# An order of work for a fused decoder layer: denser attention pairs, seven rounded weight tiles, an earlier log-sum-exp

### Which function is being tuned?

```python
h = x * (1.0 + scale) + shift                      # adaLN, from the conditioning vector c
proj = h @ w_in + b_in                             # 1024 -> 8704: q, k, v, z_attn, u_x, g_b, g_c, z_conv, g_mix_a, g_mix_b
# attention: three groups of 4 heads, head width 64, windows 128, 512, 2048 with dilation 1, 4, 16, ALiBi bias
for (window, dilation) in ((128, 1), (512, 4), (2048, 16)):
    o_g, lse_g = dilated_window_attention(q, k, v, window, dilation, slopes)
mix_w = softmax(stack(lses), axis=0)               # over the groups
o_attn = sum_over_groups(mix_w * o)
y_attn = (o_attn * silu(z_attn)) @ w_proj_attn
conv = depthwise_causal_conv3(g_c * u_x)
y_conv = (g_b * conv * silu(z_conv)) @ w_proj_conv
merged = sigmoid(g_mix_a) * y_attn + sigmoid(g_mix_b) * y_conv
x = layer_norm(alpha * x + gate * (merged @ w_out + b_out), ln_g, ln_b)
```

### What was edited?

- The tiles `kt` take places ahead of the first projections' tiles in the order of loading.
- `w_hi` has seven tiles instead of five; from the fifth rounding after the first phase's own on, roundings stand behind the reads of the first phase's results.
- `prob` has four slots instead of three.
- The pairs of attention tiles stand every 1.5 fills instead of every 2 (fills 20, 21, 23, 24, 26, 27, 29, 30 instead of 20, 22, ..., 34), and their `V` 4 fills behind `S` instead of 5. At one fill, `V` stands ahead of `T`.
- `X` stands 7 fills behind `S` instead of 6, and `o3` at fill 28 instead of 26.
- The log-sum-exp's transpose is at fill 36 instead of 43 and the mix at fills 49 to 51 instead of 53 to 55. The gate's transpose is an item of its own at fill 41.

```diff
+PROB_ROOM = 4
...
-T_LAG, V_LAG = 3, 5
+T_LAG, V_LAG, V_LAG_PAIR, X_LAG = 3, 5, 4, 7
...
-LSE_AT = 43
-
-MIX_AT = [LSE_AT + 10 + g for g in range(3)]
+LSE_AT = 36
+
+GATE_AT = 41
+
+MIX_AT = [LSE_AT + 13 + g for g in range(3)]
...
-S_AT = {a: 4 + 2 * a if a in G3_TILES else 20 + (a - G1_TILES.start) for a in (*G3_TILES, *PAIRS)}
+S_AT = {a: 4 + 2 * a if a in G3_TILES else 20 + 3 * (a - G1_TILES.start) // 4 for a in (*G3_TILES, *PAIRS)}
...
         for a in S_AT:
+            if f == S_AT[a] + (V_LAG if a in G3_TILES else V_LAG_PAIR):
+                seq.append(Item("V", a, 0, []))
+        for a in S_AT:
             if f == S_AT[a] + T_LAG:
                 seq.append(Item("T", a, 0, []))
-        for a in S_AT:
-            if f == S_AT[a] + V_LAG:
-                seq.append(Item("V", a, 0, []))
         for a in G3_TILES:
-            if f == S_AT[a] + V_LAG + 1:
+            if f == S_AT[a] + X_LAG:
                 seq += [Item("X", a, half, []) for half in range(2)]
...
-        if f == 26:
+        if f == 28:
             seq.append(Item("o3", 0, 0, [nat(2 * ATT_T + 4), nat(2 * ATT_T + 5)]))
         if f == LSE_AT:
             seq.append(Item("lse", 0, 0, []))
+        if f == GATE_AT:
+            seq.append(Item("gate", 0, 0, []))
...
+for _t in [("ks", k) for k in range(KT)] + [("kt", 0), ("kt", 1)]:
+    TILES.append(_t)
+    LAST_USE.append(-1)
+    SPLIT.append(True)
...
-HI = 5
+HI = 7
...
     SPLIT_AFTER.append(max(LAST_USE[SPLITS[_s - HI]], freed_at(SPLITS[_s] // 2), SPLIT_AFTER[-1]))
+    if _s >= KT + 4:
+        SPLIT_AFTER[-1] = max(SPLIT_AFTER[-1], FILL_POS[0] - 1)
...
-            prob = sb("prob", [P, 3, 2 * P], F32, same_place)
+            prob = sb("prob", [P, PROB_ROOM, 2 * P], F32, same_place)
...
-                    if n == FILL_POS[LSE_AT + 4]:
+                    if n == FILL_POS[LSE_AT + 6]:
                         act.wait_ge(gap_ready, 1)
                         nc.scalar.activation(wt[:], wt[:], ACT.Exp).then_inc(gap_exp, 1)
...
-                    if n == FILL_POS[LSE_AT + 3]:
+                    if n == FILL_POS[LSE_AT + 5]:
                         weigh_groups_1()
-                    if n == FILL_POS[LSE_AT + 5]:
+                    if n == FILL_POS[LSE_AT + 7]:
                         weigh_groups_2()
```

More of the change, by code:

```diff
@@ L196 @@
 NACC = 3
-PROJ = [n for n, it in enumerate(SEQ_PE) if n >= FILL_POS[0] and it.kind not in ("qt", "S", "T", "V", "lse", "out")]
+PROJ = [n for n, it in enumerate(SEQ_PE) if n >= FILL_POS[0] and it.kind not in ("qt", "S", "T", "V", "lse", "gate", "out")]
 BANK_OF = {n: u % NACC for u, n in enumerate(PROJ)}
@@ L324, in build @@
         o_lo = sb("o_lo", [P, KA, OWN], F32R)
-        sb("rest_of_prob", [P, 2 * P])
+        sb("rest_of_prob", [P, 2 * 2 * P])
         q3_hi, q3_lo = o_hi, o_lo
@@ L345, in build @@
         lse = sb("lse", [P, NATT])
-        lse_t, gate_t = k2[0:NATT, 0, 0, 0:P], k2[0:KT, 0, 1, 0:P]
+        lse_t, gate_t = k2[0:NATT, 0, 0, 0:P], c_row[0:KT, 0:P]
         lg = v1[0:HPG]
@@ L502, in _ @@
                 jobs.append((POS["o3", 0, 0], 3, "rows", 0))
-                jobs.append((POS["lse", 0, 0] + 1, 5, "gate", 0))
-                jobs.append((FILL_POS[LSE_AT + 7], 5, "groups' weights", 0))
+                jobs.append((POS["gate", 0, 0] + 1, 5, "gate", 0))
+                jobs.append((FILL_POS[LSE_AT + 8], 5, "groups' weights", 0))
                 jobs.append((POS["lse", 0, 0] + 1, 4, "lse", 0))
@@ L737, in turns @@
                             first = sum(chunks[:c])
-                            mm = nc.tensor.transpose(turn[0:keys, room + c * P:room + (c + 1) * P], prob[:, a % 3, first:first + keys],
+                            mm = nc.tensor.transpose(turn[0:keys, room + c * P:room + (c + 1) * P], prob[:, a % PROB_ROOM, first:first + keys],
                                                      const(X_ID, P))
@@ L873, in _ @@
                         pe.wait_ge(pt_ready, NATT)
+                        mm = nc.tensor.transpose(turn[0:NATT, 0:P], lse[:], const(X_ID, P))
+                    if it.kind == "gate":
                         pe.wait_ge(summed, 3 * KT)
-                        nc.tensor.transpose(turn[0:NATT, 0:P], lse[:], const(X_ID, P))
+                        pe.wait_ge(lse_copied, 1)
                         mm = nc.tensor.transpose(turn[0:KT, P:2 * P], gate_c[:], const(X_ID, P))
@@ L937, in soften @@
                     keys = {0: J3, 1: 2 * P, 2: K2}[a // 8]
-                    p = prob[:, a % 3, 0:keys]
+                    p = prob[:, a % PROB_ROOM, 0:keys]
                     act.wait_ge(max_ready, a + 1)
@@ L1192, in bias_max @@
                     wait_item(dve, "S", a, 0)
-                    if a >= 3:
-                        wait_item(dve, "T", a - 3, 0)
+                    if a >= PROB_ROOM:
+                        wait_item(dve, "T", a - PROB_ROOM, 0)
                     if a in G3_TILES:
@@ L1207, in bias_max @@
                             own_wait()
-                    nc.vector.tensor_tensor_reduce(out=prob[:, a % 3, 0:keys], in0=score[:, a % 2, 0:keys], in1=table, scale=1.0,
+                    nc.vector.tensor_tensor_reduce(out=prob[:, a % PROB_ROOM, 0:keys], in0=score[:, a % 2, 0:keys], in1=table, scale=1.0,
                                                    scalar=-3.0e38, op0=ALU.add, op1=ALU.max,
@@ L1363, in _ @@
                         nc.vector.tensor_copy(lse_t, turn[0:NATT, 0:P]).then_inc(lse_copied, 1)
+                    if it.kind == "gate":
+                        dve.wait_ge(item_done, n + 1)
                         nc.vector.tensor_copy(gate_t, turn[0:KT, P:2 * P]).then_inc(gate_copied, 1)
-                    if n == FILL_POS[LSE_AT + 3]:
+                    if n == FILL_POS[LSE_AT + 5]:
                         weigh_groups_1()
-                    if n == FILL_POS[LSE_AT + 5]:
+                    if n == FILL_POS[LSE_AT + 7]:
                         weigh_groups_2()
```

### What did one profiled run look like?

How to read it: one execution, slowest core, us unless ns; L and a number is a source line. 1 busy time by engine, 2 the same in 40 slices (tenths; PEclk the granted TensorE clock), 3 DMA queues, 4 the chain that set the end, 5 groups by cost and what they waited for, 6 DMA issues and landing times.

```text
span 401.7 us, 7240 instructions; the slowest of 8 cores (393.6 to 401.7 us)
## 1 busy us (share of the span) xinstructions
PE 355.2 (88%) x2818; PEld 318.0 (79%) x2818; DVE 251.1 (63%) x436; ACT 211.2 (53%) x361; POOL 91.4 (23%) x44
## 2 busy tenths in 40 slices
PE   0599996997989999999889999988999995999991
PEld 0499896986888778877668798887999885999881
DVE  2677775744653246484786446779841998567657
ACT  2364757756643444544564067777844753245521
POOL 0022124102922024224131022032322220003600
PEclk9999999799999999999999999988999998799997
DMA  7989999604789999995743493654792868155002
GB/s 182 332 271 293 325 315 343 246 2 158 286 248 331 307 314 270 266 324 153 235 160 108 147 308 114 210 209 158 205 277 100 318 152 291 47 171 203 2 0 104
DMA packets 23992, 85.20 MB, mean 212 GB/s; under 512 B 2276, under 2 KB 3092, under 8 KB 23832
## 3 DMA queue, kind: packets, MB, share of 16 engines
q1 hardware_dynamic: 23816, 84.69, 65.7%
q10 hardware_dynamic: 144, 0.06, 0.2%
HBM read 83.67 MB, written 1.08 MB: 211 GB/s over the span
## 4 chain that ended last, share of the span: by engine, by line
PE 51%; DMA 20%; DVE 14%; ACT 6%; issue 5%; SPq 2%; POOL 1%; DVEq 0%; ACTq 0%
PE acc L597 10%; PE acc L602 10%; PE acc L599 9%; DMA w_raw<-in_w_all 8%; DMA flow<-in_x_t 5%; PE score L700 3%; PE score L914 3%; DMA flow<-in_x 2%; PE outp L752 2%; DVE w_lo L461 2%; PE acc L649 2%; PE acc L868 2%; DMA lse_d<-k 2%; DVE k L1138 1%; PE outp L914 1%
## 5 line engine op out<-in xcount | busy, mean ns | idle before, releaser
L461 POOL TENSOR_TENSOR w_lo<-w_raw,w_hi 128x1024 fp32r<-128x1024 f32 x31 | 79.8, 2579 | 239.3 <-ACT w_hi L934 239.3
L934 ACT CAST w_hi<-w_raw 128x1024 fp32r<-128x1024 f32 x84 | 87.2, 1048 | 54.8 <-DMA w_raw<-in_w_all 30.5
L461 DVE TENSOR_TENSOR w_lo<-w_raw,w_hi 128x1024 fp32r<-128x1024 f32 x53 | 75.5, 1431 | 47.7 <-ACT w_hi L934 47.1
L597 PE MATMUL acc<-h_hi,w_hi 128*128 128x256 f32 (+2 forms) x432 | 67.6, 301 | 6.9 <-ACTq L1012 3.5
L597 PEld LDWEIGHTS acc<-h_hi,w_hi 128*128 128x128 f32 x432 | 57.9, 197 | 17.3 <-issue 11.2
L602 PE MATMUL acc<-h_hi,w_lo 128*128 128x256 f32 (+2 forms) x432 | 62.4, 287 | 1.2 <-DVE w_lo L461 1.0
L599 PE MATMUL acc<-h_lo,w_hi 128*128 128x256 f32 (+2 forms) x432 | 63.1, 290 | 0.0
L602 PEld LDWEIGHTS acc<-h_hi,w_lo 128*128 128x128 f32 x432 | 57.2, 194 | 1.6 <-DVE w_lo L461 1.2
L599 PEld LDWEIGHTS acc<-h_lo,w_hi 128*128 128x128 f32 x432 | 58.2, 197 | 0.0
L940 ACT ACTIVATE prob<-prob,neg_m 128x128 f32<-128x128 f32 (+2 forms) x24 | 10.9, 456 | 49.8 <-DVE neg_m L1212 49.8
L586 POOL CAST h_lo<-lr 128x384 fp32r<-128x384 f32 x8 | 11.1, 1387 | 50.8 <-DVE lr L1138 50.8
(11 more groups left out here) (194 smaller groups left out, 599.7 us busy)
## 6 DMA issues: line engine op xcount, KB each, us to landing
w_raw<-in_w_all SPq DMA_DIRECT2D x40, 1024.0 KB, 7.7
flow<-in_x_t SPq DMA_DIRECT2D x16, 512.0 KB, 6.7
flow<-in_x SPq DMA_DIRECT2D x16, 512.0 KB, 6.1
wide<-in_w_ada_t SPq DMA_DIRECT2D x12, 512.0 KB, 10.5
flow<-in_w_ada_t SPq DMA_DIRECT2D x12, 512.0 KB, 5.5
w_raw<-in_w_all SPq DMA_DIRECT2D x8, 512.0 KB, 8.7
xr<-in_xt_ext SPq DMA_DIRECT2D x8, 384.0 KB, 6.3
wide<-in_x_own SPq DMA_DIRECT2D x1, 1024.0 KB, 10.9
```

Of the source, the lines that this page charges most:

```text
L461: tt_op(raw_tile(t, w_lo), raw_tile(t, w_raw), hi_tile(t).bitcast(F32), ALU.subtract).then_inc(done, 1)
L597: nc.tensor.matmul(to, w[0](k), x[0](k), start=(first and k == 0), stop=False, skip_group_check=True)
L934: nc.scalar.copy(hi_tile(t), raw_tile(t, w_raw)).then_inc(hi_done, 1)
```

### How long did it take before?

| | before |
|---|---|
| time, median of 3 runs | 406.22 us (405.61 to 407.68) |
| profiled execution, its time | 403.5 us |
| its span on the slowest core (core 3) | 401.7 us |
| spans of the eight cores | 393.6 to 401.7 us |
| TensorE busy (matmul) | 355.2 us, 88% |
| VectorE busy | 251.1 us, 63% |
| ScalarE busy | 211.2 us, 53% |
| GpSimd busy | 91.4 us, 23% |
| DMA moved | 85.20 MB, mean 212 GB/s |

### Did it help?

The kernel now needs 2.8% more time.

The changed kernel took 417.82 us (median of 4 runs, 414.62 to 429.16) beside 405.92 us for the kernel before: 1.0282 times as long, interval 1.0221 to 1.0343. It is slower by about 11 us.

A forecast was written before the change was run, and what follows sets the result against it. TensorE, busy 88% of the span, was taken as the bound, leaving idle gaps and lowered clock to win. Terms of 0, -2.2, -1, -3.5 and -6.5 summed to -13 us; with 1 to 2 returned, 395 us, 388 to 401 in 8 of 10.

The forecast's parts named there:

- the ring of seven: Wait of 2.2 us for a rounded tile after the first phase: seven slots let it be rounded earlier, -2.2 us.
- The closing term: Loads before 160 us: they are near their limit there, which may return 1 to 2 us.
- The first phase: Gap at the first phase's end, 3.5 us for ScalarE's reads of q: stays, same four roundings ahead, 0.
- The X waits and the denser pairs: Waits of X for staged copies, 1.8 and 1.4 us: go; denser pairs' softmax on VectorE returns about 2: -1 us.
- The T waits in the zc stretch: Two T waits, 3.2 us, and about 3 us of lost clock where VectorE is nearly full: -3.5 us.
- The first pa product: 4.4 us gap until VectorE mixed the groups, and about 2.5 us of half clock behind: go, -6.5 us.
- The strongest way to the other side: Pairs every 1.5 fills: ScalarE and VectorE block each other, TensorE waits about 2 us per pair, 409 us; slower 0.04.

### Why was the prediction wrong?

The forecast was 395 us, faster by 11; the kernel took 417.82 us beside 405.92 us, a ratio of 1.028, slower by 11.

**The main cause.** Raising the ring of rounded tiles from five to seven also moved the roundings of nearly all later tiles about two projections earlier in ScalarE's list, and with them the subtractions in VectorE's and GpSimd's. The loads they need did not move: they wait for the ring of five pairs of raw tiles. So ScalarE reached 17 roundings at or one projection behind the point where their load was released, against 2 before, and stood there; copies of probabilities and reads of PSUM banks behind them came late. Its wait for weight loads rose from 30.5 to 76.8 us, and behind the first phase (80 to 350 us) from 5.1 to 51.6 us. With the places alone put back, seven slots and all the rest of the change kept, the kernel took 390.37 us beside 402.43 us, a ratio of 0.969 instead of 1.028: that is about 24 us. With ScalarE's places left early and only the subtractions moved back, about 9 of them came back (406.20 us beside 403.06 us). The kernel before with only the seven tiles and the order of loading that belongs to them took 417.80 us beside 402.43 us.

**The step that failed** was the one on the ring of seven: "with seven slots that tile is rounded earlier: -2.2 us". The wait of 2.2 us went, and with five tiles in the changed kernel it was there again, 2.2 us. But the term took "earlier" for a gain in itself and was not followed to the other tiles. The place of a rounding is the last use of the tile seven back; the load's release is the last use of the pair of raw tiles five pairs back. Set side by side, the distance shrinks for many tiles from 2 or 3 projections to 0 or 1, and a load took 7.7 us in the median to land before, while a projection takes about 3. The trace of the kernel before had both numbers. What the term cost in place of bringing 2.2 us is about 24 us against the same seven tiles rounded later. The closing term, loads near their limit "may return 1 to 2 us", saw the loads only as bandwidth. With seven eighths of most of the loads of x left out, the kernel still took 405.67 us beside 403.06 us. What mattered more was when a load is issued relative to the instruction that waits for it.

**The first phase.** The forecast said that the gap of 3.5 us for ScalarE's reads of q stays, as the same four roundings stand ahead of them. It was 3.0 us. Right.

**The X waits and the denser pairs.** The forecast took 3.2 us off for one more fill of lag and gave 2 us back for the density. The waits of `X` went. With the roundings put back TensorE waited 1.8 us for a pair's bias and maximum and 0.2 us for a staged copy, which are the 2 us given back. But 2.1 us more went to matmuls that waited for the bank that ScalarE's share of `X` gives back, and the kernel before had no such wait. So this term, forecast at -1 us, came out near +1 us by its waits: the cause was right, the balance was not.

**The T waits in the zc stretch.** Forecast -3.5 us for 3.2 us of waits and about 3 us of clock. From 260 to 300 us TensorE was idle for 3.4 us at a clock of 0.91 before; with the change it was idle for none at 1.00, and with the roundings put back for 1.6 us at 1.00. The waits of `T` and the lowered clock went: right, as far as one stretch tells, since the kernels are not at the same item at the same time.

**The first pa product.** The row of 4.4 us labelled "issue" was read as the wait for the mix, as VectorE and ScalarE worked through the mix in just that time. It vanished, with the half clock behind it. From 300 to 345 us idle fell from 6.3 to 3.4 us and the clock rose from 0.93 to 1.00. Right for the gap, but 4.0 us of waits for late bank reads stood near there in the changed kernel. With the roundings put back they were 3.4 us on the slowest core and at most 1.6 us on the others.

**The loads.** The forecast let 1 to 2 us return because loads are near their limit before 160 us. With the roundings put back, a far tile's `V` waited 2.0 us for its load of x on the slowest core, where the kernel before had 0.3 us. Right in size.

**The sum and the other side.** With the roundings put back, the ratio of 0.969 makes 12.6 us on 402.43, where the forecast's sum was 13. That the two agree is in part luck, as sizes of opposite sign were off. With five rounded tiles and the old order of loading, and the rest of the change kept, the ratio of 0.980 makes 8 us, where the forecast had 11 for these parts less 1 to 2 for the loads. Seven tiles with late roundings and the new order brought another 4 to 5 us, where the forecast had 2.2. The waits of `X`, of `T` and of the first `pa` product were not taken apart by runs of their own. What the forecast missed is one cost larger than all of them. The strongest way to the other side named the right symptom, ScalarE and VectorE held up behind each other, but the wrong trigger: with five rounded tiles, the denser pairs and the earlier log-sum-exp gave 395.04 us beside 402.43 us.

The Trainium skill, "Perfetto Trace Analysis", section Optimization Strategy under Identifying Performance Opportunities, says that gaps which repeat can mean too few buffers for the next tile. Here two more buffers brought new gaps: added to the kernel before with the order of loading that belongs to them, they took it to 417.80 us beside 402.43 us, and with the same buffers and late roundings in the changed kernel the waits for copied probabilities were gone. The same section advises to find how what is waited for could start sooner; here that leads to the release of the load. No run made the ring of raw tiles deeper, so whether that would do as well is open.

### What carries over to other kernels?

When a producer's place in an in-order list is computed from the depth of its output ring, a deeper ring moves it towards the release of its input. Write down for each such instruction when its input's load is released and when the engine arrives, and keep at least the load's flight time between them (here 7 us, over two projections); place it by the later of the two rules, not by the ring. Keeping two projections between them gave back about 17 of the 24 us here; the old places, four or five projections behind the release for most tiles, gave back all 24. A large idle row on an engine off the critical path (ScalarE waiting for loads, 30.5 us before and 76.8 us after) is harmless only as long as nothing urgent stands right behind it, and it is the first row to check when instructions on that engine move.

### What did the runs show that was not expected?

The harm was larger than the idle time alone: from 120 to 260 us TensorE had 14.8 us more of idle time, and the granted clock fell from 1.00 to between 0.90 and 0.93 in three stretches of 140 us together, which by their lengths is about 12 us at the full clock's rate (40 x 0.10 + 40 x 0.07 + 60 x 0.09). That is an estimate from above, as part of the lowered clock fell into idle time. The 3.95 us without a matmul between 150 and 160 us were two waits, of 1.5 and 2.5 us, with 1.0 us of matmuls between them; 5 us at 0.50 followed, during which TensorE was busy for 4.91 us.

The slowest cores of two kernels are to be compared with care. From 60 to 80 us, around the unchanged gap of the first phase, the granted clock was 0.83 on the slowest core before and 1.00 on the slowest core after, but over the eight cores it ran from 0.83 to 1.00 in both kernels.
